# Two changes of order in a RetNet / gMLP inference step: decode heads prepared one head ahead, the v-norm inside the projection loop

## The chip, the cores and the metric

The kernel runs on the 8 cores of one Trainium2 chip, and every core runs the same program on its own share: one of the 8 prompt sequences (2048 tokens) and 16 of the 128 decode rows. The time is the device time of the slowest core in microseconds. No core waits for another inside the program.

## The reference, cut to what matters

Two layers: retention with four heads, then a chunked gMLP. The prompt rows and the decode rows go through the same two mixers. For a decode row the retention state of each head (256 x 512, f32) is read, decayed, updated by one key and value and written back.

```python
def _retention_block(q, k, v, s0, lg):        # decode: L = 1
    ...
    o = o + jnp.einsum('bihd,bhde->bihe', q, s0) * cross[None, :, :, None]
    s1 = jnp.exp(L * lg)[None, :, None, None] * s0 + jnp.einsum('bjhd,bjhe->bhde', k_dec, v)
    return o, s1

def _retention_mixer(x, s0, pos, w_in, gn_gain, w_out):
    q, k, v, g = jnp.split(x @ w_in, [...], axis=-1)      # then rotary on q and k
    ...                                                   # o normalised per head
    y = (jax.nn.silu(g) * o).astype(x.dtype) @ w_out
    return y, s1

def _chunk_mlp_mixer(x, w_in, ln_g, ln_b, w_s, b_s, w_out):
    u, v, g = jnp.split(x @ w_in, 3, axis=-1)
    u = jax.nn.gelu(u, approximate=False)
    v = _layer_norm(jax.nn.gelu(v, approximate=False), ln_g, ln_b)
    mixed = jnp.einsum('gij,bcjgd->bcigd', ws, vc) + b_s
    return (u * mixed * jax.nn.silu(g)) @ w_out, v

x = LayerNorm(ALPHA * x + mixer(x))                       # after each layer
```

## The kernel before

**Prompt part.** `build_program` walks the 2048 tokens in four blocks of 512 (`for b in range(NB)`), each of four chunks of 128 rows. A block goes through retention (`gen_proj` of head h+1 interleaved with `gen_ret` of head h) and then through the gMLP. Weights come as bf16 slabs: `Win` has three slots of 1 MB, `Wout` two of 0.5 MB. `release` of a slot at once writes the next load of the plan into a queue: in block 0 into POOL's (with a cast from f32, and a copy back to the scratch tensors `wscr_in` and `wscr_out` by SP), later into SP's, from the scratch. Every engine and queue works off its own list in order; a wait stands in that list in front of the instruction that needs it.

**The gMLP's v-norm.** For each of four slabs s of 512 columns and each of four chunks c, TensorE does 8 matmuls into one of the six PSUM buffers, ScalarE applies Gelu into a scratch tile, VectorE takes `bn_stats` of it and casts it into `GV[:, c, :]`. A second loop, behind all 16 of these steps, then goes over the four chunks: `bn_aggr` on VectorE, the four small operations of `rstd_chain` on GpSimd, and one Identity activation on ScalarE over all 2048 columns of the chunk, with scale and bias from the chain. `gen_ug(0)` comes next: per tile t it has 8 matmuls for u, 8 for g, and four 128-column matmuls from `GV` (one per chunk, into `pm`), then Gelu and Silu on ScalarE. TensorE's list has the 16 matmuls of t = 0 ahead of the first one that reads `GV`, and the matmuls of t = 1 behind all four.

**Decode part.** It begins behind a barrier. There are 64 units (4 heads x 16 rows). A unit's state, 512 KB, lies in one of the four tiles `tmpk`; `load_unit(u + 3)` is written into SP's list while unit u is worked on. Per unit: GpSimd makes a masked key `km`, TensorE does two matmuls (key times value), VectorE updates the two halves of the state, ScalarE casts it to bf16 (`s1`) and its queue stores the 512 KB to `ss`, and TensorE multiplies the unit before by its query into the accumulator `pos_`. Around the units each head has a head part: three projections of 8 matmuls from slabs (`proj`), an activation copy, six rotary operations on VectorE, transposes, and the masked query `qTm`; and a tail: `stats`, the activation `on`, the gate product into `gts` on GpSimd, transposes of `gts`, 8 matmuls with the two `Wout` slabs, and the sums into `Rs`. All of a head stands in order: head part, 16 units, tail, then the next head part. `Win.release` of a head's slabs (inside the head part) issues the next head's slab loads, and `Wout.release` (at the tail's end) the next head's two `Wout` loads, all on SP's list, in front of that head's next `load_unit`. After the fourth head come a layer norm and the gMLP for the 16 rows.

Nearly every instruction is recorded at one line, that of the helper; it is told apart here by its tiles. `sb_arB` holds `GV`, and in decode `km`, `s1`, `gts` and the like; `ps_pf` are the PSUM buffers, `sb_mvt` the means and scales, `sb_tmpf` the scratch tiles.

Of the kernel before, what the change touches and what calls it, by code (L numbers as in the profile page):

```python
# [15 lines left out]
H = 4  # L16
# [3 lines left out]
NS = 16  # L20
# [222 lines left out]
def build_program(gl, g1, do_sample=True):  # L243
# [9 lines left out]
    with ExitStack() as es:  # L253
# [57 lines left out]
        def v3(ap, a):  # L311
            return ap.rearrange("p (a b) -> p a b", a=a)
# [223 lines left out]
        for b in range(NB):  # L536
# [159 lines left out]
            for s in range(4):  # L696
                sl, slr, i_sl = Win.next(w_in_mlp, [(2048 + s * 512, 512, 0)])
                for c in range(NCH):
# [80 lines left out]
        if do_sample:  # L779
# [67 lines left out]
            for h in range(H):  # L847
# [3 lines left out]
                woh = [Wout.next(w_out_ret, h * 512, nh) for nh in range(2)]  # L851
# [22 lines left out]
                transposes_to(qkb, [qkb_r], 2, NS,  # L874
                              lambda pv, pr: fw.op('dve', 'tensor_copy', qTs, pv, reads=[pr], writes=[qTs_r]))
                fw.op('dve', 'tensor_tensor', qTm, qTs.unsqueeze(2).to_broadcast([128, 2, NS, NS]),
                      dmk.unsqueeze(1).to_broadcast([128, 2, NS, NS]), ALU.mult, reads=[qTs_r, A_r], writes=[qTm_r])
                pos_, posr = pacc, pacc_r
                prev = None
                for bb in range(NS):  # L880
                    u = h * NS + bb
                    sv3, str_ = loaded[u]
                    km, kmr = km_ring.get()
                    fw.op('pool', 'tensor_scalar', km, qkb[:, 256:512], dk16[:, bb:bb + 1], 1.0, ALU.mult, ALU.mult,
                          reads=[qkb_r, A_r], writes=[kmr])
                    s1, s1r = s1b_ring.get()
                    for dt in range(2):
                        pu, pur = pf5.get()
                        fw.op('pe', 'matmul', pu[:], km[:, dt * 128:(dt + 1) * 128], vsb, start=True, stop=True,
                              reads=[kmr, vs_r], writes=[pur])  # L890
                        fw.op('dve', 'scalar_tensor_tensor', sv3[:, dt, :], sv3[:, dt, :], g1[h], pu[:], ALU.mult, ALU.add,
                              reads=[pur, str_], writes=[str_])
                    fw.op('act', 'activation', s1, sv3, AF.Copy, reads=[str_], writes=[s1r])
                    fw.dma('act', do['ss'][bb, h].rearrange("(dt p) e -> p dt e", p=128), sv3, reads=[str_], out=True)
                    if u + 3 < len(units):
                        load_unit(u + 3)
                    for (pbb, ps1, ps1r) in ([prev] if prev is not None else []) + ([(bb, s1, s1r)] if bb == NS - 1 else []):
                        for dt in range(2):
                            fw.op('pe', 'matmul', pos_[0:NS, :], qTm[:, dt, pbb, :], ps1[:, dt, :],
                                  start=(pbb == 0 and dt == 0), stop=(pbb == NS - 1 and dt == 1),  # L900
                                  reads=[qTm_r, ps1r], writes=[posr], inc=True)
                    prev = (bb, s1, s1r)
                mv, mr = stats([pos_[0:NS, :]], NS, [posr])
                on, onr = tfAll.get()
                fw.op('act', 'activation', on[0:NS, :], pos_[0:NS, :], AF.Identity, scale=mv[0:NS, 2:3], bias=mv[0:NS, 3:4],
                      reads=[posr, mr], writes=[onr])
                fw.op('pool', 'tensor_tensor', gts[:, h * 512:(h + 1) * 512], on[0:NS, :], sgs[0:NS, :], ALU.mult,
                      reads=[onr, sgsr], writes=[gts_r])
                transposes_to(gts[:, h * 512:(h + 1) * 512], [gts_r], 4, NS,
                              lambda pv, pr: fw.op('dve', 'tensor_tensor', gTs[:, h * 4:(h + 1) * 4, :], pv,  # L910
# [114 lines left out]
```

How the kernel before makes its waits and increments, by code:

```python
            def run(name, e):  # L148
                for fn, waits, inc, dtok in self.q[name]:
                    for key, val in waits:
                        e.wait_ge(handle(key), val)
                    ins = getattr(e, fn[0])(*fn[1], **fn[2])
                    if inc:
                        ins.then_inc(esem[name], 1)
                    if dtok is not None:
                        ins.then_inc(handle(dtok[0]), 16)
                if name == 'sp':
                    fin = {}
                    for key, val, _ in self.final:
                        fin[key] = max(fin.get(key, 0), val)
                    for key, val in fin.items():
                        e.wait_ge(handle(key), val)
```

## Time and profile before

| what | us |
|---|---|
| median of the runs (lowest, highest; 3 runs) | 2275.45 (2273.66, 2366.93) |
| the profiled execution's own time | 2272.3 |
| its span on the slowest core (core 7) | 2270.5 |
| spans of the eight cores | 2246.3 to 2270.5 |
| busy: PE, DVE, ACT, POOL | 1408.8, 871.9, 696.4, 528.6 |
| decode part, from its first load to the end of the span | about 1857 to 2270.5 |

The span runs from the first to the last instruction of the slowest core. Busy times overlap across engines. What counts for a change is not an engine's share but which wait ends last at the place that is changed, so the timeline of that place is what to read. Mean granted TensorE clock is 0.79 of full speed on all cores, and both dies agree (2257.4 and 2258.4 us).

### The profile page before, as it was taken

How to read it: one execution, taken by the hardware profiler on the slowest of the kernel's cores; microseconds unless marked ns; L12 is line 12 of the kernel's file. 1: busy time of each engine (PE TensorE's matmuls, PEld its weight loads, DVE VectorE, ACT ScalarE, POOL GpSimd, SP SyncE). 2: the span in 40 equal slices, each digit the busy share in tenths (PEclk: the TensorE clock that was granted, in tenths of full speed). 3: DMA queues.
4: the chain of work that ended last, by engine and by line, in shares of the span. 5: the costliest groups of instructions: out<-in, count | busy, mean ns of one | idle time of the engine just before them, and what ended most of it. 6: DMA issues, size and time to landing. Idle time of an engine off the chain costs nothing.

```text
span 2270.5 us, 22061 instructions; the slowest of 8 cores (2246.3 to 2270.5 us)
## 1 busy us (share of the span) xinstructions
PE 1408.8 (62%) x6002; PEld 575.1 (25%) x6002; DVE 871.9 (38%) x1446; ACT 696.4 (31%) x881; POOL 528.6 (23%) x877
## 2 busy tenths in 40 slices
PE   0667526775877368757754786787466835555524
PEld 0233212332333133323322332333133310111011
DVE  0134434333344443344444334444453343333421
ACT  0122213442222235412322553222226512222212
POOL 1235311211333212113421111333202111111131
PEclk9989757887999589879976898899678965555566
DMA  9598726784422022433210233322032339888933
GB/s 191 122 185 171 148 57 114 156 173 124 147 94 93 1 93 102 125 117 111 93 56 27 103 112 111 140 93 94 19 114 99 112 109 292 278 278 267 306 126 123
DMA packets 112983, 299.47 MB, mean 132 GB/s; under 512 B 8000, under 2 KB 45152, under 8 KB 97488
## 3 DMA queue, kind: packets, MB, share of 16 engines
q1 hardware_dynamic: 55264, 226.62, 29.1%
q0 software_dynamic: 40192, 37.88, 12.3%
q10 hardware_dynamic: 17408, 33.56, 4.0%
q8 instruction: 52, 0.85, 0.1%
q14 instruction: 67, 0.55, 0.1%
HBM read 258.13 MB, written 77.79 MB: 148 GB/s over the span
## 4 chain that ended last, share of the span: by engine, by line
PE 42%; DMA 15%; DVE 13%; ACT 10%; issue 9%; POOL 8%; another core or an unknown queue 2%; DVEq 0%; POOLq 0%; SPq 0%; ACTq 0%
PE ps_pf L152 41%; DMA sb_tmpk<-st 4%; POOL sb_mvt L152 4%; ACT L152 4%; DVE sb_tmpk L152 3%; ACT sb_tmpf L152 3%; DVE sb_stt L152 3%; DMA ss<-sb_tmpk 3%; DVE sb_tmpf L152 3%; POOL sb_arB L152 2%; DMA sb_slab<-w_in_mlp 2%; ACT sb_tmpk L152 2%; DMA sb_xb<-x 2%; ACT sb_arB L152 1%
## 5 line engine op out<-in xcount | busy, mean ns | idle before, releaser
L152 PE MATMUL ps_pf<-sb_slab,sb_arB 128*128 128x512 bf16 (+1 forms) x1280 | 400.0, 461 | 246.0 <-POOL sb_arB L152 74.6
L152 PE MATMUL ps_pf<-sb_XT,sb_slab 128*128 128x512 bf16 x1536 | 409.4, 418 | 87.3 <-DVE sb_tmpf L152 38.2
L152 PE MATMUL ps_pf<-sb_slab,sb_XT 128*128 128x512 bf16 x1536 | 361.9, 389 | 41.3 <-DVE sb_tmpf L152 16.8
L152 ACT ACT_TABLE_LOAD x137 | 175.8, 1283 | 287.1 <-PE ps_pf L152 258.7
L152 POOL TENSOR_TENSOR sb_arB<-sb_tmpf 128x512 bf16<-128x512 f32 (+1 forms) x132 | 167.0, 1265 | 409.6 <-DVE sb_tmpf L152 400.7
L152 DVE TENSOR_TENSOR sb_R<-sb_R,ps_pf 128x512 f32<-128x512 f32 x192 | 131.9, 687 | 314.1 <-PE ps_pf L152 314.1
L152 PEld LDWEIGHTS ps_pf<-sb_slab,sb_arB 128*128 128x128 bf16 (+1 forms) x1280 | 132.2, 109 | 440.2 <-issue 357.2
L152 POOL TENSOR_SCALAR sb_mvt<-sb_mvt 128x1 f32<-128x1 f32 (+1 forms) x238 | 52.9, 222 | 801.2 <-DVE sb_mvt L152 780.5
L152 PEld LDWEIGHTS ps_pf<-sb_XT,sb_slab 128*128 128x128 bf16 x1536 | 159.1, 106 | 302.4 <-issue 164.4
L152 PE MATMUL ps_pf<-sb_arB 128*128 128x128 bf16 (+2 forms) x384 | 141.8, 476 | 127.0 <-ACT sb_arB L152 109.5
L152 PEld LDWEIGHTS ps_pf<-sb_slab,sb_XT 128*128 128x128 bf16 x1536 | 150.8, 100 | 228.9 <-issue 67.7
L152 ACT ACTIVATE sb_tmpf<-ps_pf 128x512 f32<-128x512 f32 (+1 forms) x208 | 123.3, 596 | 127.9 <-PE ps_pf L152 120.1
L152 ACT ACTIVATE sb_tmpf<-ps_pf,sb_mvt 128x512 f32<-128x512 f32 (+1 forms) x68 | 52.8, 777 | 306.5 <-POOL sb_mvt L152 299.3
L152 DVE SCALAR_TENSOR_TENSOR sb_tmpk<-sb_tmpk,ps_pf 128x512 f32<-128x512 f32 x128 | 87.6, 688 | 134.0 <-DMA sb_tmpk<-st 104.5
L152 PE MATMUL ps_pf<-sb_arB,sb_tmpf 128*128 128x512 bf16 x192 | 69.7, 421 | 82.4 <-DVE sb_tmpf L152 82.4
L152 ACT ACTIVATE sb_arB<-sb_tmpk 128x1024 bf16<-128x1024 f32 x64 | 67.6, 1056 | 162.6 <-DVE sb_tmpk L152 146.5
L152 ACT ACTIVATE sb_tmpk<-sb_R,sb_mvt 128x1024 f32<-128x1024 f32 x32 | 39.7, 1240 | 228.6 <-POOL sb_mvt L152 228.6
L152 DVE TENSOR_TENSOR sb_tmpk<-sb_tmpk,sb_lnb 128x1024 f32<-128x1024 f32 (+1 forms) x51 | 62.5, 1225 | 113.6 <-ACT sb_tmpk L152 111.2
L152 DVE BATCH_NORM_STATS2 sb_stt<-ps_pf 128x6 f32<-128x512 f32 (+1 forms) x68 | 47.5, 699 | 141.2 <-PE ps_pf L152 141.2
L152 POOL TENSOR_TENSOR sb_tmpf<-sb_tmpf,sb_arF 128x512 bf16<-128x512 f32 x64 | 81.2, 1269 | 65.7 <-ACT sb_tmpf L152 55.5
L152 PEld LDWEIGHTS ps_pf<-sb_arB 128*128 128x128 bf16 (+2 forms) x384 | 28.1, 99 | 252.1 <-issue 244.5
L152 PE MATMUL ps_pb<-sb_identb,sb_xb 128*128 128x128 bf16 x256 | 27.0, 268 | 104.4 <-DMA sb_xb<-x 68.1
(70 smaller groups left out, 1295.4 us busy)
## 6 DMA issues: line engine op xcount, KB each, us to landing
sb_slab<-wscr_in SPq DMA_DIRECT2D x96, 1024.0 KB, 5.4
sb_slab<-wscr_out SPq DMA_DIRECT2D x64, 512.0 KB, 3.7
sb_tmpk<-st SPq DMA_DIRECT2D x64, 512.0 KB, 6.4
ss<-sb_tmpk ACTq DMA_DIRECT2D x64, 512.0 KB, 6.4
wscr_in<-sb_slab SPq DMA_DIRECT2D x24, 1024.0 KB, 9.0
sb_slab<-w_in_mlp POOLq DMA_DIRECT2D x12, 1024.0 KB, 13.5
sb_slab<-w_in_ret POOLq DMA_DIRECT2D x8, 1024.0 KB, 19.8
wscr_out<-sb_slab SPq DMA_DIRECT2D x16, 512.0 KB, 3.7
```

The costliest lines, as they stand in the source:

```text
L152: ins = getattr(e, fn[0])(*fn[1], **fn[2])
```

## The change

First, the second loop of the v-norm goes into the first one: at the last slab (s = 3) each chunk's aggregate, chain and Identity stand directly behind its own statistics and cast, ahead of the next chunk's Gelu. Second, the decode heads are split into `pre(h)` (the head part) and `post_pe(h)` (transposes of `gts`, the output projection and its sums). `pre(0)` stands ahead of the loop and `pre(h+1)` at the start of head h, ahead of its units; `post_pe(h-1)` stands behind unit 5 of head h, and `post_pe(3)` at the end. The four small tiles of the head part exist twice. `stats`, `on` and the gate product stay behind the 16 units.

```diff
                     fw.op('dve', 'tensor_copy', GV[:, c, s * 512:(s + 1) * 512], tg_[:], reads=[tgr], writes=[GV_r[c]])
+                    if s == 3:
+                        fw.op('dve', 'bn_aggr', mv[:, 0:2], stile[:, 0:4, :], reads=[str_], writes=[str_])
+                        rstd_chain(mv, str_, 128)
+                        fw.op('act', 'activation', GV[:, c, :], GV[:, c, :], AF.Identity, scale=mv[:, 2:3], bias=mv[:, 3:4],
+                              reads=[str_, GV_r[c]], writes=[GV_r[c]])
                 Win.release(i_sl)
-            for c in range(NCH):
-                stile, mv, r = vst[c]
-                fw.op('dve', 'bn_aggr', mv[:, 0:2], stile[:, 0:4, :], reads=[r], writes=[r])
-                rstd_chain(mv, r, 128)
-                fw.op('act', 'activation', GV[:, c, :], GV[:, c, :], AF.Identity, scale=mv[:, 2:3], bias=mv[:, 3:4],
-                      reads=[r, GV_r[c]], writes=[GV_r[c]])
...
             for u in range(3):
                 load_unit(u)
-            for h in range(H):
+
+            qkb_s = [qkb, ab(512, NS)]
...
+            head = {}
+
+            def pre(h):
+                st_ = h % 2
...
                 sqk, sqk_r, i_qk = Win.next(*qk_spec(h))
...
-                woh = [Wout.next(w_out_ret, h * 512, nh) for nh in range(2)]
                 pq, pqr = proj(sqk, sqk_r)
                 Win.release(i_qk)
...
+                head[h] = (sgs, sgsr)
+
+            def post_pe(h):
+                woh = [Wout.next(w_out_ret, h * 512, nh) for nh in range(2)]
                 transposes_to(gts[:, h * 512:(h + 1) * 512], [gts_r], 4, NS,
...
                 Wout.release(woh[0][2], woh[1][2])
+
+            pre(0)
+            for h in range(H):
+                st_ = h % 2
...
+                sgs, sgsr = head[h]
+                if h + 1 < H:
+                    pre(h + 1)
+                pos_, posr = pacc, pacc_r
+                prev = None
+                for bb in range(NS):
...
+                    prev = (bb, s1, s1r)
+                    if bb == 5 and h > 0:
+                        post_pe(h - 1)
+                mv, mr = stats([pos_[0:NS, :]], NS, [posr])
...
+            post_pe(H - 1)
```

## Rows read from the trace of the kernel before

**Rows 1.** Part 1 of the page, each engine's busy time over the span.

```profile
PE 1408.8 (62%) x6002; PEld 575.1 (25%) x6002; DVE 871.9 (38%) x1446; ACT 696.4 (31%) x881; POOL 528.6 (23%) x877
```

**Rows 2.** Part 2 of the page, 40 slices of 56.8 us.

```profile
PEclk9989757887999589879976898899678965555566
DMA  9598726784422022433210233322032339888933
```

**Rows 3.** Groups of instructions by form, 0 to 1860 us.

```profile
L152 PE MATMUL ps_pf<-sb_wsTb,sb_arB 128*128 128x128 bf16 x256 | 26.9, 222 | 24.6 <-ACT sb_arB L152 24.6
```

**Rows 4.** Timeline, block 1 around the v-norm: start us, us, what, [idle before <-releaser].

```profile
832.68 0.60 ACT L152 ACTIVATE sb_tmpf<-ps_pf 128x512 f32<-128x512 f32 x1 [1.24 <-DVE sb_arB L152]
...
837.49 3.62 PE L152 MATMUL ps_pf<-sb_XT,sb_slab 128*128 128x512 bf16 x16
...
837.86 0.60 ACT L152 ACTIVATE sb_tmpf<-ps_pf 128x512 f32<-128x512 f32 x1 [1.13 <-PE ps_pf L152]
...
841.78 8.05 ACT L152 ACTIVATE sb_arB<-sb_arB,sb_mvt 128x2048 bf16<-128x2048 bf16 x4 [3.32 <-POOL sb_mvt L152]
...
849.73 0.57 ACT L152 ACTIVATE sb_tmpf<-ps_pf 128x512 f32<-128x512 f32 x1
...
849.97 0.26 PE L152 MATMUL ps_pf<-sb_wsTb,sb_arB 128*128 128x128 bf16 x1 [1.72 <-ACT sb_arB L152]
...
850.03 5.99 PE L152 MATMUL ps_pf<-sb_XT,sb_slab 128*128 128x512 bf16 x16
```

**Rows 5.** ScalarE's timeline, the same place in blocks 2 and 3.

```profile
1271.55 8.05 ACT L152 ACTIVATE sb_arB<-sb_arB,sb_mvt 128x2048 bf16<-128x2048 bf16 x4 [3.33 <-POOL sb_mvt L152]
...
1705.64 8.05 ACT L152 ACTIVATE sb_arB<-sb_arB,sb_mvt 128x2048 bf16<-128x2048 bf16 x4 [3.60 <-POOL sb_mvt L152]
```

**Rows 6.** Timeline, the same place in block 0.

```profile
376.12 0.60 ACT L152 ACTIVATE sb_tmpf<-ps_pf 128x512 f32<-128x512 f32 x1 [1.24 <-DVE sb_arB L152]
...
382.94 0.87 POOL L152 DMA_DIRECT2D sb_slab<-w_in_mlp  x1 [7.33 <-DMA wscr_in<-sb_slab]
...
398.47 0.63 PE L152 MATMUL ps_pf<-sb_wsTb,sb_arB 128*128 128x128 bf16 x4
```

**Rows 7.** Stretches of the decode: PE PEld DVE ACT POOL, clock, DMA share, GB/s.

```profile
1880.00:1938.00 58.00, 26.89 (x55) 3.32 (x54) 19.31 (x29) 15.12 (x15) 6.38 (x15) 0.50 0.94 290
1938.00:1946.00 8.00, 5.44 (x22) 2.12 (x23) 1.58 (x3) 0.52 (x2) 1.25 (x1) 0.65 0.19 49
...
2010.00:2022.00 12.00, 9.36 (x33) 3.46 (x34) 3.02 (x7) 1.69 (x3) 1.25 (x1) 0.63 0.56 150
...
2088.00:2098.00 10.00, 8.68 (x34) 3.37 (x35) 3.12 (x7) 1.17 (x2) 0.59 (x1) 0.71 0.46 132
```

**Rows 8.** Who waited in SP's queue, 1860 to 2160 us: total, times, longest.

```profile
SPq L151 <- DMA ss<-sb_tmpk: 180.3, 56, 7.9
```

**Rows 9.** Timeline, from decode head 0 to head 1.

```profile
1930.78 1.48 DVE L152 SCALAR_TENSOR_TENSOR sb_tmpk<-sb_tmpk,ps_pf 128x512 f32<-128x512 f32 x2 [3.41 <-DMA sb_tmpk<-st]
...
1933.66 1.01 PE L152 MATMUL ps_pf<-sb_arB 128*16 128x512 bf16 x2 [3.88 <-ACT sb_arB L152]
...
1938.58 1.25 POOL L152 TENSOR_TENSOR sb_arB<-sb_tmpf 16x512 bf16<-16x512 f32 x1 [1.01 <-ACT sb_tmpf L152]
...
1940.81 8.46 PE L152 MATMUL ps_pf<-sb_slab,sb_arB 128*16 128x512 bf16 x32 [0.58 <-DVE sb_arB L152]
...
1945.91 3.77 SPq L152 DMA_DIRECT2D sb_slab<-wscr_in  x3
...
1951.18 2.87 DVE L152 SCALAR_TENSOR_TENSOR sb_tmpk<-sb_tmpk,ps_pf 128x512 f32<-128x512 f32 x4 [0.36 <-PE ps_pf L152]
...
1962.07 1.48 DVE L152 SCALAR_TENSOR_TENSOR sb_tmpk<-sb_tmpk,ps_pf 128x512 f32<-128x512 f32 x2 [4.85 <-DMA sb_tmpk<-st]
```

**Rows 10.** Timeline, start of decode head 0.

```profile
1869.12 3.77 SPq L152 DMA_DIRECT2D sb_slab<-wscr_in  x3
...
1885.36 1.48 DVE L152 SCALAR_TENSOR_TENSOR sb_tmpk<-sb_tmpk,ps_pf 128x512 f32<-128x512 f32 x2 [4.79 <-DMA sb_tmpk<-st]
```

More of the change, by code:

```diff
@@ L846, in build_program @@
                 load_unit(u)
-            for h in range(H):
+            qkb_s = [qkb, ab(512, NS)]
+            vsb_s = [vsb, ab(512, NS)]
+            qTs_s = [qTs, v3(ab(2 * NS), 2)]
+            qTm_s = [qTm, ab(2 * NS * NS).rearrange("p (a b c) -> p a b c", a=2, b=NS)]
+            qkb_rs = [qkb_r, Res("qkb1")]
+            vs_rs = [vs_r, Res("vs1")]
+            qTs_rs = [qTs_r, Res("qTs1")]
+            qTm_rs = [qTm_r, Res("qTm1")]
+            head = {}
+            def pre(h):
+                st_ = h % 2
+                qkb_, qkbr_, vsb_, vsr_ = qkb_s[st_], qkb_rs[st_], vsb_s[st_], vs_rs[st_]
                 sqk, sqk_r, i_qk = Win.next(*qk_spec(h))
@@ L873, in build_program @@
                 fw.op('act', 'activation', sgs[0:NS, :], pg_[0:NS, :], AF.Silu, reads=[pgr], writes=[sgsr])
[L874 to L908, printed above, removed]
+                transposes_to(qkb_, [qkbr_], 2, NS,
+                              lambda pv, pr: fw.op('dve', 'tensor_copy', qTs_s[st_], pv, reads=[pr], writes=[qTs_rs[st_]]))
@@ L909, in build_program @@
+                fw.op('dve', 'tensor_tensor', qTm_s[st_], qTs_s[st_].unsqueeze(2).to_broadcast([128, 2, NS, NS]),
+                      dmk.unsqueeze(1).to_broadcast([128, 2, NS, NS]), ALU.mult, reads=[qTs_rs[st_], A_r], writes=[qTm_rs[st_]])
+                head[h] = (sgs, sgsr)
+            def post_pe(h):
+                woh = [Wout.next(w_out_ret, h * 512, nh) for nh in range(2)]
                 transposes_to(gts[:, h * 512:(h + 1) * 512], [gts_r], 4, NS,
@@ L919, in build_program @@
                 Wout.release(woh[0][2], woh[1][2])
+            pre(0)
+            for h in range(H):
+                st_ = h % 2
+                qkb_, qkbr_, vsb_, vsr_ = qkb_s[st_], qkb_rs[st_], vsb_s[st_], vs_rs[st_]
+                qTm_, qTmr_ = qTm_s[st_], qTm_rs[st_]
+                sgs, sgsr = head[h]
[4 more added lines that the diff above has]
+                for bb in range(NS):
+                    u = h * NS + bb
+                    sv3, str_ = loaded[u]
+                    km, kmr = km_ring.get()
+                    fw.op('pool', 'tensor_scalar', km, qkb_[:, 256:512], dk16[:, bb:bb + 1], 1.0, ALU.mult, ALU.mult,
+                          reads=[qkbr_, A_r], writes=[kmr])
+                    s1, s1r = s1b_ring.get()
+                    for dt in range(2):
+                        pu, pur = pf5.get()
+                        fw.op('pe', 'matmul', pu[:], km[:, dt * 128:(dt + 1) * 128], vsb_, start=True, stop=True,
+                              reads=[kmr, vsr_], writes=[pur])
+                        fw.op('dve', 'scalar_tensor_tensor', sv3[:, dt, :], sv3[:, dt, :], g1[h], pu[:], ALU.mult, ALU.add,
+                              reads=[pur, str_], writes=[str_])
+                    fw.op('act', 'activation', s1, sv3, AF.Copy, reads=[str_], writes=[s1r])
+                    fw.dma('act', do['ss'][bb, h].rearrange("(dt p) e -> p dt e", p=128), sv3, reads=[str_], out=True)
+                    if u + 3 < len(units):
+                        load_unit(u + 3)
+                    for (pbb, ps1, ps1r) in ([prev] if prev is not None else []) + ([(bb, s1, s1r)] if bb == NS - 1 else []):
+                        for dt in range(2):
+                            fw.op('pe', 'matmul', pos_[0:NS, :], qTm_[:, dt, pbb, :], ps1[:, dt, :],
+                                  start=(pbb == 0 and dt == 0), stop=(pbb == NS - 1 and dt == 1),
+                                  reads=[qTmr_, ps1r], writes=[posr], inc=True)
+                    prev = (bb, s1, s1r)
+                    if bb == 5 and h > 0:
+                        post_pe(h - 1)
+                mv, mr = stats([pos_[0:NS, :]], NS, [posr])
+                on, onr = tfAll.get()
+                fw.op('act', 'activation', on[0:NS, :], pos_[0:NS, :], AF.Identity, scale=mv[0:NS, 2:3], bias=mv[0:NS, 3:4],
+                      reads=[posr, mr], writes=[onr])
+                fw.op('pool', 'tensor_tensor', gts[:, h * 512:(h + 1) * 512], on[0:NS, :], sgs[0:NS, :], ALU.mult,
+                      reads=[onr, sgsr], writes=[gts_r])
```

10 lines of the change are left out of this document (5 added, 5 removed).

## The prediction

> **What bounds the kernel now.** I read the page's busy times first [rows 1]: TensorE is busy for 62% of the span and no engine is full, so no engine's share prices this change. Next the 40 slices [rows 2]: up to slice 33 (about 1870 us) the DMA share is mostly 0 to 4 tenths and the granted clock 7 to 10 tenths, that is a prompt part with TensorE in front and stalls between; from slice 33 to 38 the DMA share is 8 to 9 tenths and the clock 5, that is the decode's retention, bound by moving 64 states in and out. The change touches one place in each regime. So I read two timelines.
>
> At the v-norm of block 1 [rows 4] the last slab's four Gelus start at 832.68 and, 1.73 us apart, up to 837.86. TensorE does the 16 matmuls of u and g until 841.1 and then has nothing to do but wait for `GV`: the four Identities run as one piece from 841.78, 8.05 us long, and the last matmul that reads `GV` starts at 849.97. Blocks 2 and 3 show the same piece, 8.05 us long, after an idle of 3.33 and 3.60 us against 3.32 [rows 5]. Over the whole prompt part these matmuls waited 24.6 us for `sb_arB` from ScalarE [rows 3], some 8.2 us in each of blocks 1 to 3. In block 0 this wait does not show; there the weights come late and the matmuls from `GV` run at 398.47 as one piece [rows 6].
>
> In the decode [rows 7] a stretch of units has a DMA share of 0.94 at 290 GB/s. Between two heads it falls: 0.19 over 8 us, 0.56 over 12 us, 0.46 over 10 us. SP's queue waits mostly for stores that free a tile, 180.3 us in all [rows 8].
>
> **Part 1, the v-norm inside the loop.** No instruction is added or removed: 4 aggregates, 16 small GpSimd operations and 4 Identities per block in either kernel. What changes is ScalarE's order, from Gelu x4, Identity x4 to Gelu, Identity, Gelu, Identity and so on, and with it a wait: Identity of chunk c needs the statistics, the cast and the GpSimd chain that hang on Gelu c, and behind this waiting Identity stands Gelu c+1, which nothing else holds up. Who waits for it: VectorE's statistics of c+1, its chain, its Identity, at last `GV`.
>
> The length of one turn is in [rows 4]: from the start of the last Gelu to the first Identity, whose wait ended with GpSimd's operation on the scales, 841.78 - 837.86 = 3.92 us is close to one chunk's own way (the first chain started only after the last statistics, so it is that way to within a few tenths). An Identity passes the engine on after (849.73 - 841.78) / 4 = 1.99 us. A turn is 5.91 us. In the changed kernel the fourth Identity of block 1 starts at 832.68 + 3 x 5.91 + 3.92 = 854.33, ends 8.05 - 3 x 1.99 = 2.08 later at 856.41, and the last `GV` matmul starts 0.14 later, at 856.55 against 849.97: +6.6 us. Block 2 is the same, +6.6. In block 3 before was 0.3 us later by itself: +6.3. In block 0 the first Gelu starts at 376.12 [rows 6], so the last `GV` matmul can start at 376.12 + 23.87 = 399.99, against about 398.8 (the last quarter of the piece at 398.47): +1.2. Sum +20.7 us.
>
> None of it lies beside other work: the matmuls of t = 1 stand behind `pm` in TensorE's list, ScalarE's Gelu and Silu of t = 0 stand behind the fourth Identity, and all that follows hangs on these two. That TensorE starts again at a low clock (16 matmuls in 5.99 us behind the wait, against 3.62 ahead of it [rows 4]) is paid already. In block 2, by the order of the PSUM ring, the u matmuls of t = 0 also need the buffer of the third Gelu, but they then run inside the wait. In block 0 one DMA is moved too: the fourth slab's release stands in POOL's list behind the loop, so behind four chains instead of ahead of them; this load, issued at 382.94 [rows 6], would go out at about 398. The slab is for `gen_ug(1)`, which starts behind the four tiles of `gen_ug(0)`, at 3.62 us for 16 matmuls [rows 4] some 14 us further on, and the loads ahead of it get the queue to themselves; I take 0, and up to 5 as the upper bound. Bounds of the whole part: below, a turn shorter by 0.5 us (GpSimd's chain might have been held back a little by four aggregates in a row): 9 turns x 0.5 = 4.5 less, 16; above, 26.
>
> A rule of the Trainium skill bears on this ("Perfetto Trace Analysis", Tensor Engine Instruction): ScalarE's execution queue is strict first in, first out, only TensorE reorders a little, and that for weight loads. The row agrees: the Gelu of u, whose matmuls were done by 839.4, starts at 849.73, behind the Identities [rows 4]. If the rule did not hold, the result would be the first rival below.
>
> **Part 2, the decode.** The number of instructions stays again, so do the bytes. The way from a head's last unit to the next head's first one is in [rows 9]: last state update 1930.78, last query matmuls 1933.66, gate product on GpSimd 1938.58, then 32 matmuls in a row from 1940.81 (8 of the output projection, 24 of the next head part), and the next update at 1951.18. The slab loads go out at 1945.91 only, behind the first projection, and the DMA engines are empty until then. Idle share times length [rows 7]: 0.81 x 8 = 6.5, 0.44 x 12 = 5.3, 0.54 x 10 = 5.4, in all 17.2 us. This is the most that a better order can win while the bytes are what they are.
>
> What comes now between the heads. For the first two: behind the last query matmuls (end 1934.67) TensorE has the 24 projection matmuls of head h+2 at once; the first 8 take 3.4 us (between half of the 5.1 us in which 16 were done by 1945.91, and 8 x 0.5 at the price of the two at 1933.66), so SP's first slab load goes out at about 1938.1, while the last stores still run. I leave 2 us of idle for the start of the transfer and the spacing of the three loads. For the third there is no head part and no weight load; the next `km` stands in GpSimd's list behind the gate product that ends at 1939.8, the first update comes at about 1941.3, its store 2 us later: I leave 4 us of the 5.4. At the start `pre(1)` puts 3 MB of slabs, at 290 GB/s [rows 7] 10.8 us, ahead of the load of unit 3, which was worked on at 1885.36, 16.2 us behind the first slab load [rows 10]; this is a shift of bytes, since the third gap has none, and costs nothing where the engines stay full. `post_pe` at unit 5 is some 5 us of TensorE work, beside a TensorE that is busy for 26.9 of 58 us [rows 7], and its two loads are 1 MB that used to lie in the gap; 0. Sum: -17.2 + 2 + 2 + 4 = -9.2 us.
>
> The same from the units: the fourth unit of head 1 was worked on 31.3 us behind the last of head 0 [rows 9]. Now 1938.1 - 1930.8 = 7.3 us to the first slab load and 16.2 from there [rows 10], so 23.5, of which 3.6 come back as the moved 1 MB: -4.2, twice. The third gap loses 4 MB, 14.5 us, gets 3.6 back, and the start pays 10.8: -0.1, and up to 7 less for the tail's matmuls and head part that no longer stand in it. That is -8.5 to -15.5. I take -9.2, near the view that counts bytes. Bounds: -17.2, all idle gone, and 0.
>
> Against a gain here stands a statement of the Trainium skill ("HBM Reference", Specifications): two cores share one memory stack and each gets its share when both stream. If idle time on one core is already used by its neighbour, filling it wins nothing. No row here shows the pairs; by this the sum of part 2 would be 0.
>
> **Sum.** +20.7 - 9.2 = +11.5 us. The profiled execution took 2272.3, the median of the runs is 2275.45, 3 us more; so the profiled one becomes about 2284 and the median 2287.0. A measurement of this kernel can tell about 2% from no change, 45 us, so this is within it.
>
> **Rivals.**
>
> *The fold hides the norm, not slower.* If Gelus were not held up by the waiting Identities, the first Identity could start at 832.68 + 3.92 = 836.6, and ScalarE would have four Identities and two Gelus left: 4 x 1.99 + 2 x 0.6 = 9.2, end at 845.8, 4.1 us before now. Three blocks: -12.3, with the decode 2275.45 - 12.3 - 9.2 = 2254. For it: the first three chunks' statistics are there 5 us before the first Identity runs. Against it: the Gelu at 849.73 [rows 4]. It decides from the turn: with part 2 as above the kernel is not slower if a turn takes under 5.91 - 11.5 / 9 = 4.6 us. 10%.
>
> *The decode gains nothing.* The gaps are filled, but units run slower for it since the memory is the limit. For it: 290 GB/s at a share of 0.94, so packets are slow rather than few [rows 7]. 2275.45 + 20.7 = 2296. 15%.
>
> *The decode gets slower.* The slabs in front of unit 3 starve the units and nothing gives the 10.8 us back, since between heads the 24 matmuls still stand in front of the units. Place: head 0. It decides if the gaps keep more than 17.2 us of idle. 2275.45 + 20.7 + 10.8 = 2307. 8%.
>
> *The decode gains all of it.* -17.2: 2279. 5%, with the forecast's own spread.
>
> **How the numbers follow.** The forecast has 62%, its own range is 2275 to 2296: decode -17 to -4 with the fold at 17 to 24. The range that should hold 8 in 10 reaches from the middle between forecast and fold rival to the slow case: 2266 to 2304. Faster by over 2% (under 2230) no case gives: 1%. Slower by over 2% (over 2321) needs both upper bounds and more: 2%. Within 2%: 97%.
>
> **What would show it.** Right: in blocks 1 to 3 four separate Identities of 2.08 us, each followed by one Gelu, 5.9 us from one Gelu of the last slab to the next, the matmuls from `GV` waiting some 15 us in each block in place of 8.2, the last one 23.9 us behind the first Gelu of the slab instead of 17.3. In the decode a DMA share over 0.8 in the first two gaps, the fourth unit's update about 23 us behind the last one, a gap without slab loads before head 3, and an update of unit 3 later than now against the first slab load by some 10 us. Wrong: Gelus in a row between Identities, a turn under 4.6 us, or a decode whose units take longer than the 3.8 us each of now (1885.36 to 1930.78, 12 units [rows 9, 10]) with a full DMA.

## The result

| | median us | lowest to highest | runs |
|---|---|---|---|
| changed kernel | 2287.76 | 2275.01 to 2405.69 | 24 |
| kernel before, same chips | 2274.68 | 2264.35 to 2411.94 | 24 |

The ratio is 1.0054, 95% interval 1.003 to 1.0079: the change costs 12 us, between 7 and 18. That is within the 2%, and clear of zero. The medians hold some disturbed runs; the ratios leave those out, and are used below.

The profiled execution took 2278.39 us; its slowest core is core 1, with a span of 2276.7. From part 2 of its page:

```profile
PEclk9999758896999679879976898899678966555566
DMA  9598626784422023433210233423031339998833
```

They look like [rows 2]; a change of half a per cent does not show in shares. It shows at the two places.

**The v-norm.** First the group that answers to [rows 3], matmuls out of `GV` in the prompt part:

```profile
L152 PE MATMUL ps_pf<-sb_wsTb,sb_arB 128*128 128x128 bf16 x256 | 26.7, 223 | 36.9 <-ACT sb_arB L152 33.0 <-ACT sb_tmpf L152 3.9
```

The wait was 24.6 us and is 36.9 now (33.0 on the Identities, 3.9 on a Gelu's PSUM buffer). It is some 15 us only in blocks 1 and 3, and 5 in block 0; in block 2 TensorE waits 12 us, but 10 of them stand in front of the u and g matmuls. ScalarE's timeline in block 1 of core 1, the answer to [rows 4]:

```profile
828.17 0.60 ACT L152 ACTIVATE sb_tmpf<-ps_pf 128x512 f32<-128x512 f32 x1 [1.24 <-DVE sb_arB L152]
832.09 2.09 ACT L152 ACTIVATE sb_arB<-sb_arB,sb_mvt 128x2048 bf16<-128x2048 bf16 x1 [3.32 <-POOL sb_mvt L152]
834.09 0.58 ACT L152 ACTIVATE sb_tmpf<-ps_pf 128x512 f32<-128x512 f32 x1
837.91 2.09 ACT L152 ACTIVATE sb_arB<-sb_arB,sb_mvt 128x2048 bf16<-128x2048 bf16 x1 [3.25 <-POOL sb_mvt L152]
...
844.03 2.09 ACT L152 ACTIVATE sb_arB<-sb_arB,sb_mvt 128x2048 bf16<-128x2048 bf16 x1 [3.54 <-POOL sb_mvt L152]
...
849.86 2.09 ACT L152 ACTIVATE sb_arB<-sb_arB,sb_mvt 128x2048 bf16<-128x2048 bf16 x1 [3.25 <-POOL sb_mvt L152]
```

The four Identities stand alone, each behind a wait of 3.25 to 3.54 us for GpSimd's scales, and each is followed at once by the next Gelu: from Identity to Identity it takes 5.82, 6.12 and 5.83 us, 5.92 on the mean. From the first Gelu of the slab to the end of the fourth Identity it is 851.95 - 828.17 = 23.8 us; before it was 849.83 - 832.68 = 17.2. TensorE at the same place:

```profile
832.98 3.71 PE L152 MATMUL ps_pf<-sb_XT,sb_slab 128*128 128x512 bf16 x16
...
852.09 0.26 PE L152 MATMUL ps_pf<-sb_wsTb,sb_arB 128*128 128x128 bf16 x1 [5.57 <-ACT sb_arB L152]
852.15 6.36 PE L152 MATMUL ps_pf<-sb_XT,sb_slab 128*128 128x512 bf16 x16
```

Its 16 matmuls are done at 836.69 and the next 16 start at 852.15, a hole of 15.5 us with four small matmuls in it, against 8.9 before [rows 4]. They take 6.36 us where the same 16 took 5.99 before, and 3.7 ahead of the wait. The granted clock agrees: 1.00 of full speed over the 16 matmuls ahead of the wait, the upper of its two levels, and 0.56 over the 16 behind it (0.60 before), so for most of them the lower one.

**The decode.** Stretches of the slowest core, columns as in [rows 7]: one with units, then the three places between heads.

```profile
1903.00:1950.00 47.00, 24.66 (x52) 3.07 (x50) 16.51 (x24) 13.73 (x13) 5.14 (x11) 0.50 0.95 303
1950.00:1965.00 15.00, 9.24 (x34) 3.10 (x32) 7.48 (x15) 3.48 (x5) 4.64 (x9) 0.73 0.90 293
2021.00:2036.00 15.00, 10.17 (x34) 3.26 (x34) 7.78 (x15) 4.76 (x7) 4.60 (x9) 0.73 0.93 301
2092.00:2105.00 13.00, 3.88 (x8) 0.69 (x8) 4.20 (x7) 2.38 (x4) 4.29 (x9) 0.50 0.60 204
```

The first two places are full now, 0.90 and 0.93 (idle 1.5 and 1.0 us); the third is not, 0.60 (5.2 us). The step from head 0 to head 1, the answer to [rows 9]:

```profile
1950.27 1.48 DVE L152 SCALAR_TENSOR_TENSOR sb_tmpk<-sb_tmpk,ps_pf 128x512 f32<-128x512 f32 x2 [2.13 <-DMA sb_tmpk<-st]
...
1953.96 6.74 PE L152 MATMUL ps_pf<-sb_slab,sb_arB 128*16 128x512 bf16 x24
...
1957.33 3.77 SPq L152 DMA_DIRECT2D sb_slab<-wscr_in  x3
...
1963.46 2.86 DVE L152 SCALAR_TENSOR_TENSOR sb_tmpk<-sb_tmpk,ps_pf 128x512 f32<-128x512 f32 x4
...
1974.96 1.48 DVE L152 SCALAR_TENSOR_TENSOR sb_tmpk<-sb_tmpk,ps_pf 128x512 f32<-128x512 f32 x2 [5.48 <-DMA sb_tmpk<-st]
```

The slab loads go out 7.06 us behind the last update (15.1 before), the next update comes 13.2 us behind it (20.4 before), and the fourth unit's 24.7 (31.3 before). At the start of the decode, the answer to [rows 10]:

```profile
1882.24 14.16 SPq L152 DMA_DIRECT2D sb_slab<-wscr_in  x6
...
1908.41 1.48 DVE L152 SCALAR_TENSOR_TENSOR sb_tmpk<-sb_tmpk,ps_pf 128x512 f32<-128x512 f32 x2 [5.58 <-DMA sb_tmpk<-st]
```

Unit 3 is worked on 26.2 us behind the first slab load, in place of 16.2: six slab loads, not three, stand in front of it.

By stage, as a mean over the eight cores of each profiled execution (the border is the statistics of the last prompt chunk's layer norm, the end is VectorE's last instruction):

| | prompt ends at | decode takes | sum |
|---|---|---|---|
| before | 1836.5 | 419.2 | 2255.7 |
| changed | 1858.6 | 405.6 | 2264.2 |
| difference | +22.1 | -13.6 | +8.5 |

One execution places a stage no better than this: five kernels with the old prompt code (before, e2, e5, e6, e7) end their prompt part between 1832 and 1845 us on the mean of their cores, and three with the new decode (changed, e2, e4) need 405.6 to 412.0 us for it. The waits at the two places, and the ratios of e1 and e2 below, are the firmer numbers.

### The profile page after: what moved, and what is told of

The parts are those of the page before. It is cut to its first block, busy times and chain, and to the rows that moved or that the text cites. A ratio compares the mean times of both kernels' runs of the same rounds, so it can differ in the third digit from the quotient of the medians.

```text
span 2276.7 us, 22018 instructions; the slowest of 8 cores (2257.9 to 2276.7 us)
## 1 busy us (share of the span) xinstructions
PE 1405.9 (62%) x6002; PEld 574.7 (25%) x6002; DVE 873.6 (38%) x1446; ACT 695.9 (31%) x881; POOL 528.6 (23%) x877
## 4 chain that ended last, share of the span: by engine, by line
PE 40%; DVE 14%; DMA 13%; issue 11%; ACT 10%; POOL 9%; another core or an unknown queue 2%; DVEq 0%; POOLq 0%; SPq 0%; ACTq 0%
PE ps_pf L152 39%; POOL sb_mvt L152 5%; DVE sb_stt L152 4%; ACT L152 4%; ACT sb_tmpf L152 4%; DMA sb_tmpk<-st 3%; DVE sb_tmpk L152 3%; DMA ss<-sb_tmpk 3%; DVE sb_tmpf L152 2%; POOL sb_arB L152 2%; ACT sb_tmpk L152 2%; DMA sb_xb<-x 2%; DMA sb_slab<-w_in_mlp 1%; DVE sb_arB L152 1%
```

## The experiments

All in five rounds, each against the kernel before on the same chip. Each ratio stands with its 95% interval.

| run | v-norm | decode | ratio | interval |
|---|---|---|---|---|
| e1 | fold | before | 1.0108 | 1.0082 to 1.0133 |
| e2 | before | new | 0.9928 | 0.9901 to 0.9954 |
| e3 | in the loop, Gelus first | before | 0.9927 | 0.9901 to 0.9954 |
| e4 | as e3 | new | 0.9898 | 0.9874 to 0.9922 |
| e5 | before | head part behind unit 8 | 0.9923 | 0.9895 to 0.9952 |
| e6 | before | e5 and early keys | 0.9908 | 0.9881 to 0.9936 |
| e7 | before | e2 and early keys | 0.9911 | 0.9874 to 0.9948 |
| e8 | half on VectorE, Gelus first | before | 0.9911 | 0.9879 to 0.9944 |
| e9 | fold, on VectorE | before | 0.9991 | 0.9969 to 1.0012 |
| e10 | on VectorE, Gelus first | before | 0.9905 | 0.9872 to 0.9938 |
| e11 | as e10 | as e6 | 0.9837 | 0.9811 to 0.9862 |

### The two parts apart: e1 and e2

Each is the kernel before with one part of the diff applied whole; nothing else differs. The lines that the fold adds are shown again; the second loop, which it takes out, is not.

```diff
# e1: the v-norm's part of the diff alone; e2: all but this part
                     fw.op('dve', 'tensor_copy', GV[:, c, s * 512:(s + 1) * 512], tg_[:], reads=[tgr], writes=[GV_r[c]])
+                    if s == 3:
+                        fw.op('dve', 'bn_aggr', mv[:, 0:2], stile[:, 0:4, :], reads=[str_], writes=[str_])
+                        rstd_chain(mv, str_, 128)
+                        fw.op('act', 'activation', GV[:, c, :], GV[:, c, :], AF.Identity, scale=mv[:, 2:3], bias=mv[:, 3:4],
+                              reads=[str_, GV_r[c]], writes=[GV_r[c]])
...
```

> Only the first part of the change: the v-norm inside the projection loop, the decode as before. Theory (ScalarE's list in order makes each Gelu of the last slab wait for the Identity of the chunk before, a turn of 5.9 us, 6.6 us later per block in blocks 1 to 3 and 1.2 in block 0): +20.7 us, ratio 1.009, that is more than the whole change. Rival (the fold hides the norm, the loss lies in the decode): a ratio of 0.995. Rival (the two parts give half each): 1.003.

> Only the second part: decode heads prepared one head ahead, the v-norm as before. Theory (17.2 us of idle DMA between the heads, of which 8 stay): -9.2 us, ratio 0.996. Rival (the memory is the limit, or the neighbour had used the gaps): 1.000. Rival (the slabs ahead of unit 3 starve the units and nothing gives it back): +10.8 us, 1.005.

Measured: 1.0108, that is +25 us (+19 to +30), and 0.9928, that is -16 us (-23 to -11). So the small result is two larger ones of opposite sign; the rival by which the fold hides the norm is out by far, and so are the two by which the decode wins nothing or loses. The sum, +8, agrees with +12 within their intervals. The 1.009 expected for e1 lies in its interval; the 0.996 for e2 lies just outside, so the decode wins more than was forecast. The stretches between heads in e2:

```profile
1934.00:1949.00 15.00, 9.74 (x32) 3.32 (x32) 7.75 (x15) 3.93 (x6) 4.64 (x9) 0.72 0.88 277
2005.00:2020.00 15.00, 9.06 (x32) 3.09 (x32) 7.70 (x15) 3.61 (x6) 4.62 (x9) 0.73 0.92 290
2077.00:2090.00 13.00, 2.87 (x6) 0.56 (x6) 4.24 (x8) 2.69 (x3) 4.29 (x9) 0.50 0.57 195
```

0.88, 0.92 and 0.57: the picture of the changed kernel, with the old v-norm. The mean decode of e2 is 408.1 us. In e1 it is 424.3 with the old decode code, and e1's prompt ends at 1866.2, which is 7.6 us later than the changed kernel's with the same prompt code; of these, 5.5 us are there before the first Gelu of block 0's last slab, so ahead of anything that the change touches.

### Why the fold costs: e3, e9

e3 keeps the aggregate and the chain in the loop, and changes only where the Identities stand in ScalarE's list.

```diff
# e3, against the fold
-                        fw.op('act', 'activation', GV[:, c, :], ...)
+                        for ci in {2: (0,), 3: (1, 2, 3)}.get(c, ()):
+                            mvi, ri = vst[ci][1], vst[ci][2]
+                            fw.op('act', 'activation', GV[:, ci, :], GV[:, ci, :], AF.Identity, scale=mvi[:, 2:3], bias=mvi[:, 3:4],
+                                  reads=[ri, GV_r[ci]], writes=[GV_r[ci]])
```

> The v-norm inside the loop with the same instructions, but ScalarE's order is Gelu 0, 1, 2, Identity 0, Gelu 3, Identity 1, 2, 3; the decode as before. Theory (only the place of the waiting Identity in ScalarE's list costs): the first Identity starts 4.1 us behind the first Gelu instead of 9.1, the fourth ends about 12.8 us behind it instead of 17.2 before and 23.7 with the fold, so -4.4 us in each of blocks 1 to 3, -13 us, ratio 0.994. Rival (something else of the fold costs, such as GpSimd's chain between VectorE's statistics, or the moved weight load of block 0): no better than before, 1.000 or above.

Measured 0.9927 (0.994 expected, in the interval). ScalarE in block 1:

```profile
838.10 0.60 ACT L152 ACTIVATE sb_tmpf<-ps_pf 128x512 f32<-128x512 f32 x1 [1.24 <-DVE sb_arB L152]
...
842.14 2.10 ACT L152 ACTIVATE sb_arB<-sb_arB,sb_mvt 128x2048 bf16<-128x2048 bf16 x1
...
844.62 6.06 ACT L152 ACTIVATE sb_arB<-sb_arB,sb_mvt 128x2048 bf16<-128x2048 bf16 x3
```

No Identity in it waits any more. The first Gelu of the slab is at 838.10, the last Identity ends at 850.68: 12.6 us, where 12.8 was expected, 17.2 is the kernel before and 23.8 the fold. The 16 matmuls behind the wait take 5.12 us in place of 5.99 too, at a granted clock of 0.70 in place of 0.60. So the fold's idea was worth having; what spoiled it is one place in a list.

e9 is the other half of the test: the fold exactly as in the change, every normalisation behind its own chain, but on VectorE.

```diff
# e9, against the fold
-                        fw.op('act', 'activation', GV[:, c, :], GV[:, c, :], AF.Identity, scale=mv[:, 2:3], bias=mv[:, 3:4],
-                              reads=[str_, GV_r[c]], writes=[GV_r[c]])
+                        fw.op('dve', 'tensor_scalar', GV[:, c, :], GV[:, c, :], mv[:, 2:3], mv[:, 3:4], ALU.mult, ALU.add,
+                              reads=[str_, GV_r[c]], writes=[GV_r[c]])
```

> The fold exactly as in the change (each normalisation straight behind its own chunk's chain), but the normalisation is VectorE's multiply-and-add (0.81 us in e8) instead of ScalarE's Identity; decode as before. Theory (what costs is which list the waiting instruction stands in, and how long the turn gets): no Gelu waits, but VectorE's next statistics do, a turn of 0.6 + 0.3 + 0.4 + 1.8 + 0.8 = 4.0 us; the last normalisation ends 0.8 + 3 x 4.0 + 3.2 + 0.8 = 16.8 us behind the first Gelu against 17.2 before and 23.7 in the fold: ratio 0.999. Rival (the fold costs by something else, as e1): 1.01. Rival (the wait costs nothing on VectorE's list): 10 us, 0.991.

Measured 0.9991. VectorE in block 1 (statistics and normalisations):

```profile
825.92 0.69 DVE L152 BATCH_NORM_STATS2 sb_stt<-sb_tmpf 128x6 f32<-128x512 f32 x1 [0.81 <-ACT sb_tmpf L152]
...
829.45 0.81 DVE L152 TENSOR_SCALAR sb_arB<-sb_arB,sb_mvt 128x2048 bf16<-128x2048 bf16 x1 [2.34 <-POOL sb_mvt L152]
830.18 0.69 DVE L152 BATCH_NORM_STATS2 sb_stt<-sb_tmpf 128x6 f32<-128x512 f32 x1
...
833.34 0.81 DVE L152 TENSOR_SCALAR sb_arB<-sb_arB,sb_mvt 128x2048 bf16<-128x2048 bf16 x1 [1.98 <-POOL sb_mvt L152]
...
841.13 0.81 DVE L152 TENSOR_SCALAR sb_arB<-sb_arB,sb_mvt 128x2048 bf16<-128x2048 bf16 x1 [1.98 <-POOL sb_mvt L152]
```

The wait has moved to VectorE's list: the second chunk's statistics start at 830.18, when the first normalisation is done, and a turn is 3.89 us (829.45 to 833.34; 4.0 expected). With the first Gelu 0.77 us ahead of the first statistics, the last normalisation ends 841.94 - 825.15 = 16.8 us behind it, the number expected, and 0.4 us better than before. With the turn a third shorter the fold's loss is gone, and with the list freed (e3) it is a gain; of the rivals, that something else in the fold costs is out.

### The v-norm without Identities: e8, e10

e8 puts chunks 2 and 3 on VectorE behind all Gelus; e10 all four, the first behind the third chunk's statistics, the rest behind the fourth's.

```diff
# e10, against e3
-                            fw.op('act', 'activation', GV[:, ci, :], GV[:, ci, :], AF.Identity, scale=mvi[:, 2:3], bias=mvi[:, 3:4],
-                                  reads=[ri, GV_r[ci]], writes=[GV_r[ci]])
+                            fw.op('dve', 'tensor_scalar', GV[:, ci, :], GV[:, ci, :], mvi[:, 2:3], mvi[:, 3:4], ALU.mult, ALU.add,
+                                  reads=[ri, GV_r[ci]], writes=[GV_r[ci]])
```

> Decode as before; the v-norm behind all four Gelus of the last slab, the chains inside the loop, chunks 0 and 1 normalised on ScalarE, chunks 2 and 3 on VectorE (multiply and add by the same two scalars). Theory (the waiting list is the cost): no Gelu waits, the last normalisation ends about 10.5 us behind the first Gelu against 17.2 before and 12.8 in e3, if one such VectorE operation takes 1.1 us: -6.7 us in each of blocks 1 to 3, -20 us, ratio 0.991. Rival (VectorE takes 2.2 us or more per chunk): end at 12 us, -15 us, 0.993, as e3.

> Decode as before; all four normalisations on VectorE, the first behind the third chunk's statistics, the other three behind the fourth's. Theory: end 10.3 us behind the first Gelu, as e8's: ratio 0.991; perhaps 0.990, since ScalarE's Gelu and Silu of the first tile no longer stand behind anything. Rival (VectorE becomes the bound at this place): 0.994.

Measured 0.9911 and 0.9905, the two not to be told apart. VectorE in e10, block 1, with one operation of GpSimd's third chain between:

```profile
830.50 0.69 DVE L152 BATCH_NORM_STATS2 sb_stt<-sb_tmpf 128x6 f32<-128x512 f32 x1 [0.81 <-ACT sb_tmpf L152]
...
836.27 1.27 POOL L152 TENSOR_TENSOR sb_mvt<-sb_mvt,sb_mhalf 128x1 f32<-128x1 f32 x1
...
836.76 0.74 DVE L152 TENSOR_SCALAR sb_arB<-sb_arB,sb_mvt 128x2048 bf16<-128x2048 bf16 x1
...
840.51 0.81 DVE L152 TENSOR_SCALAR sb_arB<-sb_arB,sb_mvt 128x2048 bf16<-128x2048 bf16 x1 [1.32 <-POOL sb_mvt L152]
```

The four normalisations are over at 841.32, 11.6 us behind the first Gelu (829.73, 0.77 ahead of the statistics), a little later than the 10.3 expected (e8's slowest core has 10.4 to 11.0 by block). The statistics are not late for it: those of the fourth chunk start 0.74 us behind its Gelu, as ever. What is late is GpSimd's chain. Its power operation takes 0.57 us by itself, and 1.27 here, where VectorE's normalisation of 0.74 us runs beside it. In e10 this operation meets a normalisation 64 times over the eight cores and four blocks, and takes 1.04 us on the mean then; in e8 it does so 32 times, with 0.90. In block 1 three waits of this kind (0.99 us in place of 0.52 for two small ones, 1.27 and 0.82 in place of 0.57) add 1.4 us to the chains, about the 1.3 that were missed. Beside e3's Identities on ScalarE the power operation stays at 0.57.

### The decode: e5, e6, e7

e5 moves the head part; e6 and e7 write the keys of the next head's first two units into GpSimd's list ahead of the tail, e6 on top of e5, e7 on top of e2. The cuts are against the changed kernel.

```diff
# e5 and e6
-                if h + 1 < H:
-                    pre(h + 1)
...
                     if bb == 5 and h > 0:
                         post_pe(h - 1)
+                    if bb == 8 and h + 1 < H:
+                        pre(h + 1)
# e6 and e7
-                    km, kmr = km_ring.get()
-                    fw.op('pool', 'tensor_scalar', km, ...)
+                    km, kmr = early.pop(0) if early else make_km(h, bb)
...
+                if h + 1 < H:
+                    early += [make_km(h + 1, 0), make_km(h + 1, 1)]
                 mv, mr = stats([pos_[0:NS, :]], NS, [posr])
```

> Decode as in e2, but the next head's head part stands behind unit 8 of a head instead of ahead of its units; the v-norm as before. Theory (what counts is the idle DMA between heads, and slab loads in a gap fill it): all three gaps become like the third one of e2, with some 6 us idle each, 18 us against 10: 8 us slower than e2, ratio 0.996. Rival (what counts is the way from one head's last unit to the next one's first, and the 10.8 us at the start): both get shorter, 5 to 10 us faster than e2, 0.989.

> As e5, and the masked keys of the next head's units 0 and 1 stand in GpSimd's list ahead of the old head's statistics chain and gate product. Theory (in a gap without head part the first update waits for the key behind the gate product, and the DMA engines run dry meanwhile): the gaps shrink from 6 us of idle to 2, 12 us faster than e5, ratio 0.991. Rival (the accumulator bank or the stores set the gap): as e5, 0.996.

> As e2, with the early keys of e6. Theory: only the third gap has no head part, so 4 us faster than e2 there and nothing in the other two: ratio 0.991. Rival (key order does not matter): as e2, 0.993.

e5 was 0.9923, and I had expected 0.996: a miss, and the rival's 0.989 is outside the interval too. Its 64 units, first as a whole, then the three places between heads:

```profile
1858.00:2131.00 273.00, 152.49 (x389) 28.59 (x387) 106.17 (x175) 76.96 (x79) 37.77 (x79) 0.57 0.91 298
1924.00:1936.00 12.00, 3.50 (x8) 0.56 (x6) 3.58 (x7) 1.88 (x3) 4.29 (x9) 0.50 0.82 243
1995.00:2008.00 13.00, 3.73 (x8) 0.56 (x6) 4.28 (x8) 2.46 (x3) 4.32 (x9) 0.50 0.77 248
2065.00:2077.00 12.00, 3.88 (x8) 0.68 (x8) 3.33 (x7) 2.83 (x3) 4.12 (x9) 0.50 0.80 275
```

These places have no head part, like the third one of e2, and the next update comes as late as there (some 10.5 us behind the last one), but their shares are 0.82, 0.77 and 0.80, 2.2, 3.0 and 2.4 us idle, where e2's third has 0.57 and 5.6. The idle time of such a gap is not a fixed 6 us. What makes e2's third one emptier was not settled; a guess is that the units there had caught up with their loads, while in e5 the slab loads of unit 8 leave a backlog that reaches the gap. The updates fit it: the last four of a head lie within 7.0 to 8.9 us in front of e5's gaps, and within 11.7 and 14.2 us in front of the third one of the changed kernel and of e2, so in e5 more stores and loads are let go just ahead of the gap.

The key order, on the other hand, does what was said. In e2 the third gap reads: gate product, the two keys, the first updates:

```profile
2084.78 1.25 POOL L152 TENSOR_TENSOR sb_arB<-sb_tmpf 16x512 bf16<-16x512 f32 x1 [1.01 <-ACT sb_tmpf L152]
2086.03 0.93 POOL L152 TENSOR_SCALAR sb_arB<-sb_arB,sb_arF 16x256 bf16<-16x256 bf16 x2
...
2087.51 2.87 DVE L152 SCALAR_TENSOR_TENSOR sb_tmpk<-sb_tmpk,ps_pf 128x512 f32<-128x512 f32 x4 [5.83 <-PE ps_pf L152]
```

The keys start at the instant the gate product ends. With early keys, e7's third gap and then e6 (all units, three gaps):

```profile
2071.00:2078.00 7.00, 2.83 (x6) 0.54 (x6) 4.06 (x8) 1.64 (x2) 1.18 (x4) 0.50 0.94 268
```

```profile
1875.00:2143.00 268.00, 154.65 (x389) 29.08 (x387) 106.77 (x176) 76.84 (x79) 37.54 (x79) 0.56 0.94 304
1944.00:1953.00 9.00, 3.84 (x8) 0.66 (x8) 3.17 (x6) 2.50 (x4) 2.85 (x6) 0.50 0.87 286
2012.00:2022.00 10.00, 4.06 (x9) 0.66 (x8) 3.88 (x7) 2.08 (x4) 3.45 (x8) 0.50 0.92 299
2083.00:2090.00 7.00, 2.83 (x6) 0.54 (x6) 3.60 (x7) 1.57 (x2) 1.19 (x4) 0.50 0.88 263
```

In e7 the third place has a share of 0.94 where e2 had 0.57, in e6 the gaps have 0.87 to 0.92, and all units together 0.94 in place of e5's 0.91: idle 16.1 us in place of 24.6. In time, 0.9908 against 0.9923 and 0.9911 against 0.9928, the steps are in the right direction and smaller than the intervals, so by time alone they are not shown. For e6 that is a miss: 12 us against e5 had been expected, 3 were measured; its 0.991 was met only because e5 was already faster than forecast.

### Put together: e4 and e11

e4 is e3's v-norm with the change's decode, e11 is e10's with e6's.

> The order of e3 for the v-norm together with the new decode. Theory: the two are in different stages, so they add: -13 - 9.2 = -22 us, ratio 0.990, faster than both kernels. Rival (one gives the other back, since a core that ends its prompt part earlier meets the others in the decode): only -10, 0.996.

> e10's v-norm and e6's decode (head part behind unit 8, early keys). Theory (different stages, they add): 0.991 x 0.991, ratio 0.982, 41 us faster than the kernel before. Rival (they overlap in what they save, since all cores reach the memory-bound stage sooner): 0.986.

e4 gives 0.9898, as expected (0.990). But the 0.990 was added up from the forecasts of the parts; the parts as measured, 0.9927 and 0.9928, multiply to 0.9856, which is outside e4's interval (0.9874 to 0.9922). With the parts' own intervals the shortfall of 0.004 is not clear of noise, and it is open whether the two gains add in full. e11 gives 0.9837; its interval, 0.9811 to 0.9862, holds both the 0.982 expected and, just, the rival's 0.986, so it does not decide between them; its parts as measured, 0.9905 and 0.9908, multiply to 0.9814. It has a median of 2244.65 against 2284.81 in its rounds: the fastest kernel of this study, 37 us under the one before and some 50 under the changed one.

## Why the prediction was right

The forecast was 2287.0 us, and 2287.76 was measured; by its own steps:

1. **Two places of opposite sign.** The sum was put as +20.7 and -9.2. By stage the profiles show +22.1 and -13.6, by e1 and e2 it is +25 (19 to 30) and -16 (-23 to -11). Both signs and the order of size are right; both are somewhat larger than forecast, by e1 and e2 +4 and -7 us, and the two errors take each other back. That the total came out within 1 us is in part luck: the honest size of the agreement is some 5 us per part.
2. **The turn.** 5.91 us was forecast, from two rows of before; 5.82 to 6.12 were measured, 5.92 on the mean. The last matmul out of `GV` for the first tile was forecast 23.87 us behind the slab's first Gelu and started 852.09 - 828.17 = 23.92 behind it. In blocks 1 to 3 this distance is the same on all eight cores: 17.3, 17.3 and 17.6 us before, 23.9, 23.7 and 23.7 now, so +6.6, +6.4 and +6.1 where +6.6, +6.6 and +6.3 were forecast. In blocks 2 and 3 the step is what it should be: from the end of the normalisations in block 1 to the end of the prompt part, the mean over the cores is 997.3 us before and 1008.6 after.
3. **Block 0, a term that was mis-sized.** It was put at +1.2. Here is that place in the changed kernel, core 1:

```profile
371.33 0.60 ACT L152 ACTIVATE sb_tmpf<-ps_pf 128x512 f32<-128x512 f32 x1 [1.24 <-DVE sb_arB L152]
...
385.75 3.57 PE L152 MATMUL ps_pf<-sb_XT,sb_slab 128*128 128x512 bf16 x8 [6.96 <-DMA sb_slab<-w_in_mlp]
...
392.97 0.99 POOL L152 DMA_DIRECT2D sb_slab<-w_in_mlp  x1 [0.38 <-issue]
...
394.97 0.26 PE L152 MATMUL ps_pf<-sb_wsTb,sb_arB 128*128 128x128 bf16 x1 [5.33 <-ACT sb_arB L152]
```

The g slab's matmuls start at 385.75, 14.4 us behind the first Gelu, and not 19 as on core 7 before (376.12 to 395.10 in its timeline). The forecast took its weight wait from the one core on which the slab came last: on the eight cores of before this distance is 14.0 to 19.0 us. The last `GV` matmul of the first tile stood 19.8 us behind the first Gelu on their mean, and stands 23.6 behind it with the fold: +3.8 and not +1.2. Nor is the clock paid already in this block. Before there was no wait on `GV` there, and from this matmul to that of the fourth tile it took 11.2 us; now the 16 matmuls behind the new wait run slowly (6.22 us on core 1 at a granted clock of 0.57, where 16 take 3.62 at 1.00) and it takes 13.2: +2.0. The loads that `gen_ug(0)`'s end releases go out 49.3 to 54.6 us behind the load that the first v slab's release issues in the kernel before, and 56.1 to 57.5 in the changed one, on the mean +5.7. With this block 0 the four blocks give 3.8 + 2.0 + 6.6 + 6.4 + 6.1 = +24.9, which is what e1 measured. The moved load goes out 21.6 us behind the first Gelu in place of 5.5 to 6.8. The first `GV` matmul of `gen_ug(1)` came 17.8 us behind the last one of `gen_ug(0)`, 18.7 before (means of the cores), so the 0 for it holds.
4. **The idle DMA, the other term that was mis-sized.** "17.2 less 2, 2 and 4": the places kept 1.5, 1.0 and 5.2 on the changed kernel's slowest core, and the first slab load went out 7.06 us behind the last update where 7.3 had been worked out. The start paid 10.0 us for its 3 MB (26.2 in place of 16.2), where 10.8 was said, and the total shows that it was a shift and not a loss. Yet the decode gained 13.6 on the mean and 11 in e2 (419.2 against 408.1), not 9.2. The 17.2 is what was too small. It was read on one core, over stretches that leave out both ends of each gap. From the last update of a head to some 2 us behind the next one, the kernel before has on the same core:

```profile
1931.00:1953.00 22.00, 11.09 (x44) 3.78 (x44) 8.38 (x18) 3.78 (x6) 4.58 (x9) 0.71 0.68 236
2003.00:2027.00 24.00, 13.38 (x46) 4.13 (x44) 8.81 (x19) 4.20 (x6) 4.54 (x9) 0.64 0.76 238
2080.00:2102.00 22.00, 11.79 (x44) 3.97 (x44) 7.70 (x17) 3.59 (x5) 4.53 (x9) 0.68 0.71 240
```

That is 7.0, 5.8 and 6.4 us idle, 19.2 in all. On the mean over the eight cores, each from its own last update to 2 us behind the next, it is 20.8 us before, 6.4 in the changed kernel and 6.8 in e2: 14.4 and 14.0 us of idle filled, where 9.2 was forecast. The decode in the changed kernel's profile needed between 399 and 413 us by core, with the same code, so 2 us are within its spread.
5. **`post_pe`, put at 0.** It is not free in the chain:

```profile
1981.26 2.87 DVE L152 SCALAR_TENSOR_TENSOR sb_tmpk<-sb_tmpk,ps_pf 128x512 f32<-128x512 f32 x4 [4.82 <-DMA sb_tmpk<-st]
...
1985.94 3.57 PE L152 MATMUL ps_pf<-sb_slab,sb_arB 128*16 128x512 bf16 x8 [0.58 <-DVE sb_arB L152]
...
1990.22 1.48 DVE L152 SCALAR_TENSOR_TENSOR sb_tmpk<-sb_tmpk,ps_pf 128x512 f32<-128x512 f32 x2
```

The update at 1990.22 waits for matmuls that stand behind the output projection's 8. The update before is at 1981.26 (two units), so units stop for 6 us once per head. What of it reaches the end was not measured; no run leaves it out.
6. **The rivals.** "The fold hides the norm" is excluded as the fold stands, and is e3 as soon as the Gelus go first: its 4.1 us per block was worked out by the same sum that e3 then bore out (12.6 us). "The decode gains nothing", for which a page of the Trainium skill spoke ("HBM Reference", Specifications: two cores share one stack), is excluded by e2. With all eight cores filling their gaps, a stretch of units on the slowest core moves 303 GB/s in the changed kernel against 290 before, and from the first update of a state to the last one the DMA engines were busy for 3.08 us per MB before and 3.09 after, on the mean over the cores. So filling the gaps on all cores at once did not make the transfers slower. No run has a core stream alone, so the sharing itself is not shown. "The decode gets slower" is excluded too. The Trainium skill's rule of strict order on ScalarE ("Perfetto Trace Analysis", Tensor Engine Instruction) is borne out: in the changed kernel's rows no Gelu passes the Identity that waits in front of it, and e3 and e9 show the cost of that.
7. **The range.** The wider range was said to reach from the middle between forecast and fold rival to the slow case. These are 2270 and 2307, not the 2266 and 2304 that were written; the measured time lies in either.

## What to carry to other kernels

When a step is folded into a loop to overlap it, look at which engine's in-order list its waiting instruction is put in, and at what stands behind it: the fold saves nothing if the next turn's producer is behind the wait. The length of one turn can be read ahead of time, from the start of the producer to the start of the dependent instruction, plus that instruction's pitch; if it is longer than the loop's own pitch (here 5.9 against 1.7 us), write the dependent instruction two turns later, or give it to an engine whose list has room. In a stage bound by transfers, price a reordering by the idle share of the DMA engines between its parts and not by the length of the compute chain. Read it over the whole gap and on more than one core (17.2 us on three short stretches here, 20.8 over whole gaps on the mean of the cores), and read each place by itself, since one may stay empty when the others fill.

## What was not expected of the hardware

VectorE does the normalisation of 128 x 2048 bf16 with two scalars per partition in 0.74 to 0.81 us, ScalarE's Identity on the same tile takes 2.08: a factor of 2.6 to 2.8. With it the last normalisation of e10 ends 11.6 us behind the first Gelu, where e3's Identities give 12.6; by time the two are not told apart. GpSimd's power operation on 128 x 1, 0.57 us alone, took 0.82 to 1.27 us whenever such a VectorE normalisation ran beside it (e10), about as much longer as the two overlapped. And gaps with the same distance between updates (some 10.5 us) left the DMA engines idle for 2.2 to 3.0 us in e5 and 5.6 in e2; why is open.
